# Sums of squared keys: one plain f32 product replaced by a pair of fp32r products

## The chip, the cores and the metric

The kernel runs on all eight cores of one Trainium2 chip. Each core has five engines that run their own instruction streams: TensorE (PE, with its weight loads shown as PEld), VectorE (DVE), ScalarE (ACT), GpSimd (POOL) and SyncE (SP), which here only issues DMA transfers. They wait for each other by semaphores. The metric is the device time of one execution in microseconds (us), taken on the slowest of the eight cores.

## The reference

One transformer block on 512 rows of 2048 numbers. The part that matters here is the attention's keys: they are normalised over each head of 64 columns before the rotary turn.

```python
def rms_norm(x, w):
    y = xf * lax.rsqrt(jnp.mean(xf * xf, axis=-1, keepdims=True) + EPS)
    return (y * w.astype(jnp.float32)).astype(x.dtype)

h = rms_norm(x, norm_w[l])
proj = h @ w_in[l]                       # 2048 -> 6 * 1024: q, k, v, gate, pool input, pool gate
k = rms_norm(k.reshape(B, S, H, 2, d), k_norm_w)      # H = 8, d = 64
q, k = rope_partial(q, cos, sin), rope_partial(k, cos, sin)
# softmax(q k^T) twice per head, their difference times v, a norm, a gate; a pooled branch beside it
x = x + mixed @ w_out[l]
```

Everything is float32. The norm of the keys needs, for each row and each 64-column half head, the sum of the squared keys.

## The kernel before

Each core computes 64 of the 512 output rows, but the keys of all 512 rows, with the rows as the moving side. Weights come from memory as 130 tiles of 512 KB in the order of `ORDER`; the loop of TensorE goes through this list, one tile after the other, and after some tiles it does small jobs that `tasks(n)` places by hand. Kinds of tile: K (16 tiles, keys), Q, P, U, G (projections of the own rows), W and O (pool branch), V, A (attention output). K tiles are spread among the others: four rounds of four K tiles give two heads each.

Two ways of multiplying float32 stand in this kernel. A plain f32 product runs as two MATMUL instructions in the trace. The large key projection instead splits both sides into a high part rounded to fp32r (by ACT: `split_hi`, `split_xt`) and a low part, the remainder (by DVE: `split_lo`), and multiplies hi*hi, lo*hi and hi*lo, each one MATMUL instruction.

The key chain of a round r, heads 2r and 2r+1, each on tiles of 128x1024:

- DVE `k_copy(r)` (L1018) copies the keys out of PSUM into `kn` once the round's fourth K tile is done;
- ACT `k_square(r)` (L714) squares `kn` into `sq`;
- PE `key_sum(h)` (L432) multiplies `sq` with `pair_ones`, a 128x128 constant of two blocks of ones, one plain f32 product for each of the two heads;
- DVE `k_means(r)` (L1025) scales the sums into `sq`; ACT `k_log`, `k_exp` (L718, L724) make the inverse root in `g`; DVE `k_root`, `k_norm` and the rotary steps (L1034 to L1053) finish `kn`; ACT `k_high` and DVE `k_low` split it into `k_hi`, `k_lo`;
- PE `score(h)`, DVE `row_max`, ACT `softmax`, DVE `combine_rows`, PE `attend(h)`, DVE `at_scale`, ACT `at_high`, DVE `at_low` do the attention of the head.

All engines work in program order, so what stands behind a wait is late with it. The order of DVE is written out from L1122 on, that of ACT from L802 on. In round 1 (L1158 to L1179) the query chain (`q_newton`, `q_scale`, `q_rotate`, `q_low`) and the key chain are interleaved on DVE: `k_copy(1)` stands between `q_scale` and `q_rotate`. The heads of round 0 use the queries too, so `score(0)` and `attend(0)` come after round 1's key sums.

Weight tiles go through ten slots (`RAW`) as long as the split rows `xt_hi`, `xt_lo` live; a load waits until the tile ten places before it has been used (L273 to L281). When the last K tile is done (tile 66, `LAST_K`), the place of `xt_hi` becomes sixteen more slots (`e_raw`), and the loads of tiles 76 to 91 wait for that alone (L279). SP issues all loads in order.

Of the kernel before, what the change touches and what calls it, by code (L numbers as in the profile page):

```python
# [5 lines left out]
F32 = mybir.dt.float32  # L6
F32R = mybir.dt.float32r
ALU = mybir.AluOpType
ACT = mybir.ActivationFunctionType
AX_X = mybir.AxisListType.X  # L10

P = 128
CORES = 8
D = 2048
SEQ = 512
# [76 lines left out]
def hybrid_rows(nc, t):  # L92
    with ExitStack() as ctx:
        def sem(name):
            return ctx.enter_context(nc.semaphore(name))
# [6 lines left out]
        def fixed(name, shape, dt=F32, at=None):  # L102
            size = 4
            for n in shape[1:]:
                size *= n
            size = -(-size // 32) * 32
            offset = place[0] if at is None else at
            if at is None:
                place[0] += size
                assert place[0] <= end, (name, place[0])  # L110
            return nc.alloc_sbuf_tensor_at(name, shape, dt, offset=offset), offset

        xt_hi, xt_at = fixed("xt_hi", [P, KT, SEQ], F32R)
        xt_lo, _ = fixed("xt_lo", [P, KT, SEQ], F32R)
        e_raw, _ = fixed("e_raw", [P, E_SLOTS, A], at=xt_at)
        raw, _ = fixed("raw", [P, RAW, A])
        w_hi, w_at = fixed("w_hi", [P, SPLIT, A], F32R)
        w_lo, _ = fixed("w_lo", [P, SPLIT, A], F32R)
        d_whole, d_at = fixed("d_whole", [P, D_SLOTS, G, OWN])
        halo, _ = fixed("halo", [P, D])  # L120
        q_chain, _ = fixed("q_chain", [P, 2, SEQ])
        xt_raw, _ = fixed("xt_raw", [P, XT_SLOTS, SEQ], at=d_at)
        xs_raw, _ = fixed("xs_raw", [P, KT, ST, P], at=w_at)
        own_h, _ = fixed("own_h", [P, KT, OWN])
        at_hi, _ = fixed("at_hi", [P, ST, H, OWN], F32R)
        at_lo, at_lo_at = fixed("at_lo", [P, ST, H, OWN], F32R)
        at_scaled_sb, _ = fixed("at_scaled_sb", [P, ST, H, OWN], at=at_lo_at)
        x_acc, _ = fixed("x_acc", [P, SEQ], at=at_lo_at)
        x_sq, _ = fixed("x_sq", [P, X_SLOTS, SEQ], at=at_lo_at + SEQ * 4)
        x_own, _ = fixed("x_own", [P, A])  # L130
        stack, _ = fixed("stack", [P, 2, NB])
        sq, chain_at = fixed("sq", [P, 2, SEQ])
        g, _ = fixed("g", [P, 2, SEQ])
        kn, _ = fixed("kn", [P, 2, SEQ])
        rot, rot_at = fixed("rot", [P, 2, SEQ])
        halo_sq, _ = fixed("halo_sq", [P, D], at=chain_at)
        o_sb, _ = fixed("o_sb", [P, NB], at=chain_at)
        out_sb, _ = fixed("out_sb", [P, 2, NB], at=chain_at + 4096)
        k_hi, k_at = fixed("k_hi", [P, 2, SEQ], F32R)
        k_lo, _ = fixed("k_lo", [P, 2, SEQ], F32R)  # L140
        xs_hi, _ = fixed("xs_hi", [P, 2, ST, P], F32R, at=k_at)
        xs_lo, _ = fixed("xs_lo", [P, 2, ST, P], F32R, at=k_at + 4096)
        q_hi, q_at = fixed("q_hi", [P, H, P], F32R)
        q_lo, _ = fixed("q_lo", [P, H, P], F32R)
        z_st, _ = fixed("z_st", [P, Z_SLOTS, H, OWN], at=q_at)
        probs, probs_at = fixed("probs", [P, 2, SEQ])
        combine, _ = fixed("combine", [P, 2, OWN])
        diff, _ = fixed("diff", [P, H, OWN])
        eps_row, eps_at = fixed("eps_row", [P, SEQ])
        pool_gate, pool_gate_at = fixed("pool_gate", [P, H, OWN])  # L150
        attn_gate, _ = fixed("attn_gate", [P, H, OWN], at=eps_at)
        gate_t, gate_t_at = fixed("gate_t", [P, H, OWN])
        q_t, _ = fixed("q_turned", [P, SEQ], at=pool_gate_at)
        q_rot, _ = fixed("q_rot", [P, SEQ], at=gate_t_at)
        consts, _ = fixed("consts", [P, C_COLS])
        vecs, _ = fixed("vecs", [P, V_COLS])
        ident_r, _ = fixed("ident_r", [P, P])
        stack_l, _ = fixed("stack_l", [P, OWN])
        lam, _ = fixed("lam", [P, 4, HD], at=rot_at + 4096 - 1024)
        lam_prod, _ = fixed("lam_prod", [P, 2, HD], at=rot_at)  # L160
        small, _ = fixed("small", [P, 64])
        ones, _ = fixed("ones", [P, P], at=probs_at)

        ident = consts[:, C_IDENT:C_IDENT + P]
        stack_i = consts[:, C_STACK:C_STACK + OWN]
        pair_ones = consts[:, C_PAIR:C_PAIR + P]
# [16 lines left out]
        ps = ctx.enter_context(nc.psum_tensor("ps", [P, 8, NB], F32))  # L183
# [11 lines left out]
        def scratch(use):  # L195
            bank = 6 if use in USES[6] else 7
            return bank, USES[bank].index(use)

        consts_in, vecs_in, lam_in = sem("consts_in"), sem("vecs_in"), sem("lam_in")
# [15 lines left out]
        eps_ready = sem("eps_ready")  # L215
        band_done, d_ready = sem("band_done"), sem("d_ready")
        k_copied, k_squared, k_summed = sem("k_copied"), sem("k_squared"), sem("k_summed")
        k_mean, k_rstd = sem("k_mean"), sem("k_rstd")
        k_normed, k_ready, k_hi_ready, k_lo_ready = sem("k_normed"), sem("k_ready"), sem("k_hi_ready"), sem("k_lo_ready")
        scored, max_ready, exp_done, combine_ready = (sem("scored"), sem("max_ready"), sem("exp_done"),  # L220
# [12 lines left out]
        def at(T, j=0):  # L233

            return K_AT[T] + j

        def raw_tile(n):
            return raw[:, SLOT[n], :] if SLOT[n] < RAW else e_raw[:, SLOT[n] - RAW, :]
# [5 lines left out]
        def splits(T):  # L244

            return T + K_STEPS
# [92 lines left out]
        def _(pe):  # L339
            def mm(dst, lhs, rhs, start, stop):  # L340
                return nc.tensor.matmul(dst, lhs, rhs, start=start, stop=stop, skip_group_check=True)  # L341

            def take(use):

                bank, count = scratch(use)
                if count:
                    pe.wait_ge(read_out[bank], count)
                return bank
# [82 lines left out]

            def key_sum(h):  # L432
                bank = take(f"msum{h}")
                pe.wait_ge(consts_in, 16)
                pe.wait_ge(k_squared, h // 2 + 1)
                mm(ps[:, bank, :], pair_ones, sq[:, h % 2, :], True, True).then_inc(k_summed, 1)

            def score(h):
                bank = take(f"s{h}")
# [199 lines left out]
        def _(act):  # L639
# [73 lines left out]

            def k_square(r):  # L714
                act.wait_ge(k_copied, r + 1)
                nc.scalar.activation(sq[:, :, :], kn[:, :, :], ACT.Square).then_inc(k_squared, 1)

            def k_log(r):  # L718
                act.wait_ge(k_mean, 2 * r + 2)
# [170 lines left out]
        def _(dve):  # L890
            steps = [0]

            def chain(ins):
                steps[0] += 1
                ins.then_inc(dve_step, 1)
                dve.wait_ge(dve_step, steps[0])

            tt, ts, stt = nc.vector.tensor_tensor, nc.vector.tensor_scalar, nc.vector.scalar_tensor_tensor

            def split_lo(T):  # L900
                dve.wait_ge(w_hi_ready, splits(T))
                tt(w_lo[:, T % SPLIT, :], raw_tile(at(T)), w_hi[:, T % SPLIT, :].bitcast(F32), ALU.subtract  # L902
                   ).then_inc(w_lo_ready, 1)
# [41 lines left out]
            def x_means():  # L945
                dve.wait_ge(x_summed, 1)
                bank = scratch("xcol")[0]
                ts(ms[:, 0:ST], ps[:, bank, 0:ST], 1.0 / D, EPS, ALU.mult, ALU.add)
                chain(ts(ms[:, ST + 1:NS], ps[:, bank, ST:ST + 1], 1.0 / D, EPS, ALU.mult, ALU.add))
                dve.sem_inc(mean_ready, 1)  # L950
                dve.sem_inc(read_out[bank], 1)
# [45 lines left out]
            def q_scale():  # L997
                chain(tt(q_t[:, :], q_t[:, :], q_g, ALU.mult))
                chain(nc.vector.stream_shuffle(q_rot[:, :], q_t[:, :], ROPE_PARTNER))

            def q_rotate():
                q3 = [b[:, :].rearrange("p (h q) -> p h q", h=H) for b in (q_t, q_rot)]
                chain(tt(q3[0], q3[0], cosq[:, :].unsqueeze(1).to_broadcast([P, H, OWN]), ALU.mult))
                chain(tt(q3[1], q3[1], sinq[:, :].unsqueeze(1).to_broadcast([P, H, OWN]), ALU.mult))
                tt(q_t[:, :], q_t[:, :], q_rot[:, :], ALU.add).then_inc(q_ready, 1)
# [12 lines left out]
            def k_copy(r):  # L1018
                dve.wait_ge(w_used, at(ROUNDS * r + 3) + 1)
                if r:  # L1020
                    dve.wait_ge(k_hi_ready, r)
                nc.vector.tensor_copy(kn[:, :, :], ps[:, K_BANK:K_BANK + 2, :]).then_inc(k_copied, 1)  # L1022
                dve.wait_ge(k_copied, r + 1)

            def k_means(r):  # L1025
                for h in (2 * r, 2 * r + 1):
                    dve.wait_ge(k_summed, h + 1)
                    bank = scratch(f"msum{h}")[0]
                    stt(out=sq[:, h % 2, :], in0=ps[:, bank, :], scalar=1.0 / HD, in1=eps_row[:, :], op0=ALU.mult,  # L1029
                        op1=ALU.add).then_inc(k_mean, 1)  # L1030
                    dve.wait_ge(k_mean, h + 1)
                    dve.sem_inc(read_out[bank], 1)
# [102 lines left out]
            add_squares(KT - 1)  # L1135
            split_lo(4)
            k_copy(0)
            x_means()
            eps_means()
            split_lo(5)  # L1140
# [17 lines left out]
            q_newton()  # L1158
            q_scale()
            k_copy(1)  # L1160
            q_rotate()
            split_lo(9)
            q_low()
# [26 lines left out]
            scale_gate()  # L1190
            split_lo(12)
            k_copy(2)
            split_lo(13)
            k_means(2)
            k_root(2)
            k_norm(2)
# [13 lines left out]
            at_low(4)  # L1210
            at_low(5)
            k_copy(3)
            k_means(3)
            mix_pool()
            k_root(3)
# [126 lines left out]
```

## Time and profile before

| | |
|---|---|
| time, median of 3 runs | 324.21 us (323.86 to 324.39) |
| profiled execution | 321.36 us |
| its span on the slowest core (core 5), first to last instruction | 319.6 us |
| spans of the other cores | 310.2 to 315.7 us |
| PE / DVE / ACT busy | 296.2 (93%) / 142.8 (45%) / 102.4 (32%) us |
| DMA | 79.59 MB, mean 249 GB/s |

The busy shares are means over a kernel whose stages have different limits: reading 93% for PE as "PE bounds everything" would be hasty, since matmul records overlap and a cold clock or a short wait hides in them. So each stage is read by itself: the chain that ended last, then the wait that ended last at each place that the change touches, then the clock and the DMA share of that stretch.

### The profile page before, as it was taken

How to read it: one execution, taken by the hardware profiler on the slowest of the kernel's cores; microseconds unless marked ns; L12 is line 12 of the kernel's file. 1: busy time of each engine (PE TensorE's matmuls, PEld its weight loads, DVE VectorE, ACT ScalarE, POOL GpSimd, SP SyncE). 2: the span in 40 equal slices, each digit the busy share in tenths (PEclk: the TensorE clock that was granted, in tenths of full speed). 3: DMA queues.
4: the chain of work that ended last, by engine and by line, in shares of the span. 5: the costliest groups of instructions: out<-in, count | busy, mean ns of one | idle time of the engine just before them, and what ended most of it. 6: DMA issues, size and time to landing. Idle time of an engine off the chain costs nothing.

```text
span 319.6 us, 3864 instructions; the slowest of 8 cores (310.2 to 319.6 us)
## 1 busy us (share of the span) xinstructions
PE 296.2 (93%) x1500; PEld 182.6 (57%) x1500; DVE 142.8 (45%) x214; ACT 102.4 (32%) x160; POOL 16.1 (5%) x23
## 2 busy tenths in 40 slices
PE   3979999994899799999999999978799999999996
PEld 2557674563446466675765864324277777777331
DVE  1489914287395952315673203773133333331100
ACT  3597511415543132374343112323411111110200
POOL 3265200000000000000000000000000000000000
PEclk9979999997999889999999999999699999999999
DMA  6999999995657828375485686999999999999001
GB/s 158 306 333 322 314 291 315 332 327 218 233 147 227 246 87 250 135 255 186 161 266 178 199 231 189 295 344 332 344 348 343 297 332 344 338 339 310 25 22 44
DMA packets 23153, 79.59 MB, mean 249 GB/s; under 512 B 2704, under 2 KB 3344, under 8 KB 22544
## 3 DMA queue, kind: packets, MB, share of 16 engines
q1 hardware_dynamic: 23136, 79.36, 76.7%
q8 instruction: 12, 0.20, 0.3%
q14 instruction: 5, 0.04, 0.0%
HBM read 78.82 MB, written 0.52 MB: 248 GB/s over the span
## 4 chain that ended last, share of the span: by engine, by line
PE 73%; DMA 12%; DVE 7%; ACT 4%; SPq 2%; issue 1%; DVEq 0%; ACTq 0%
PE ps L341 73%; DMA e_raw<-in_w_tiles 7%; DMA raw<-in_w_tiles 5%; SPq L293 1%; ACT halo_sq L675 1%; SPq L286 1%; DVE sq L1029 0%; DVE q_lo L1011 0%; DVE rot L1044 0%; DVE rot L983 0%; DVE kn L1040 0%; DVE kn L1022 0%; DVE g L984 0%; DVE small L1062 0%; ACT w_hi L653 0%
## 5 line engine op out<-in xcount | busy, mean ns | idle before, releaser
L341 PE MATMUL ps<-xt_hi,w_hi 128*128 128x512 f32 x128 | 43.8, 425 | 7.2 <-ACT w_hi L659 4.5
L341 PE MATMUL ps<-xt_lo,w_hi 128*128 128x512 f32 x128 | 41.6, 407 | 0.1
L341 PE MATMUL ps<-raw,own_h 128*64 128x512 f32 x168 | 41.6, 612 | 0.0
L341 PE MATMUL ps<-xt_hi,w_lo 128*128 128x512 f32 x128 | 41.0, 402 | 0.0
L341 PEld LDWEIGHTS ps<-xt_hi,w_hi 128*128 128x128 f32 x128 | 24.0, 199 | 20.6 <-issue 11.3
L1114 DVE TENSOR_SCALAR z_st<-ps,vecs 128x512 f32<-128x512 f32 x16 | 12.0, 751 | 47.7 <-PE ps L341 47.7
L902 DVE TENSOR_TENSOR w_lo<-raw,w_hi 128x1024 fp32r<-128x1024 f32 x15 | 18.4, 1223 | 30.4 <-ACT w_hi L653 30.4
L341 PEld LDWEIGHTS ps<-xt_lo,w_hi 128*128 128x128 f32 x128 | 25.2, 198 | 6.4 <-DVE xt_lo L913 0.8
L341 PEld LDWEIGHTS ps<-xt_hi,w_lo 128*128 128x128 f32 x128 | 25.2, 197 | 5.7
L341 PE MATMUL ps<-at_hi,xs_hi 128*128 128x512 f32 x64 | 27.5, 430 | 0.0
L782 ACT CAST xs_hi<-xs_raw 128x512 fp32r<-128x512 f32 x16 | 9.8, 620 | 50.2 <-PE ps L341 49.1
L341 PE MATMUL ps<-at_lo,xs_hi 128*128 128x512 f32 x64 | 25.8, 403 | 0.0
L653 ACT CAST w_hi<-raw 128x1024 fp32r<-128x1024 f32 x15 | 15.7, 1048 | 23.7 <-DMA raw<-in_w_tiles 23.7
L341 PEld LDWEIGHTS ps<-raw,own_h 128*64 128x64 f32 x168 | 10.4, 139 | 19.6 <-issue 18.7
L341 PE MATMUL ps<-e_raw,gate_t 128*64 128x512 f32 x64 | 17.3, 651 | 3.3 <-DMA e_raw<-in_w_tiles 3.2
L341 PE MATMUL ps<-at_hi,xs_lo 128*128 128x512 f32 x64 | 17.1, 389 | 0.0
L341 PE MATMUL ps<-raw,d_whole 128*64 128x256 f32 x128 | 16.5, 389 | 0.0
L341 PEld LDWEIGHTS ps<-at_hi,xs_hi 128*128 128x128 f32 x64 | 12.5, 196 | 6.2 <-DVE z_st L1114 2.4
L268 POOL TENSOR_SCALAR own_h<-xt_raw,vecs 128x64 f32<-128x64 f32 x16 | 13.9, 874 | 17.2 <-DMA xt_raw<-in_x_cols 17.1
L913 DVE SCALAR_TENSOR_TENSOR xt_lo<-xt_raw,vecs,xt_hi 128x512 fp32r<-128x512 f32 x16 | 12.0, 753 | 4.6 <-ACT xt_hi L663 4.6
L341 PEld LDWEIGHTS ps<-at_lo,xs_hi 128*128 128x128 f32 x64 | 12.6, 197 | 2.3
L341 PEld LDWEIGHTS ps<-at_hi,xs_lo 128*128 128x128 f32 x64 | 12.0, 188 | 2.5
(143 smaller groups left out, 340.0 us busy)
## 6 DMA issues: line engine op xcount, KB each, us to landing
raw<-in_w_tiles SPq DMA_DIRECT2D x95, 512.0 KB, 8.9
e_raw<-in_w_tiles SPq DMA_DIRECT2D x34, 512.0 KB, 18.2
xt_raw<-in_x_cols SPq DMA_DIRECT2D x16, 256.0 KB, 9.1
xs_raw<-in_x_slices SPq DMA_DIRECT2D x4, 1024.0 KB, 22.6
halo<-in_x_halo SPq DMA_DIRECT2D x1, 640.0 KB, 15.7
raw<-in_w_first SPq DMA_DIRECT2D x4, 128.0 KB, 5.8
consts<-in_consts SPq DMA_DIRECT2D x1, 512.0 KB, 14.9
x_own<-in_x_own SPq DMA_DIRECT2D x1, 512.0 KB, 22.5
```

What stands on the lines that cost most here:

```text
L268: nc.gpsimd.tensor_scalar(own_h[:, k, :], xt_raw[:, k % XT_SLOTS, 0:OWN], nw[:, k:k + 1], None, ALU.mult).then_inc(own_h_ready, 1)
L286: sp.dma_start(raw[:, 0, cols], t["w_first"][i]).then_inc(piece_in[i], 16)
L293: sp.dma_start(xt_raw[:, k % XT_SLOTS, :], t["x_cols"][k]).then_inc(xt_in[k % XT_SLOTS], 16)
L341: return nc.tensor.matmul(dst, lhs, rhs, start=start, stop=stop, skip_group_check=True)
L653: nc.scalar.copy(w_hi[:, T % SPLIT, :], raw_tile(n)).then_inc(w_hi_ready, 1)
L675: nc.scalar.activation(halo_sq[0:HROWS, :], halo[0:HROWS, :], ACT.Square, accum_out=ss[0:HROWS, ST:ST + 1]).then_inc(halo_squared, 1)
L782: nc.scalar.copy(xs_hi[:, k % 2], xs_raw[:, k]).then_inc(xs_hi_ready, 1)
L902: tt(w_lo[:, T % SPLIT, :], raw_tile(at(T)), w_hi[:, T % SPLIT, :].bitcast(F32), ALU.subtract).then_inc(w_lo_ready, 1)
L913: stt(out=xt_lo[:, k, :], in0=xt_raw[:, k % XT_SLOTS, :], scalar=nw[:, k:k + 1], in1=xt_hi[:, k, :].bitcast(F32), op0=ALU.mult, op1=ALU.su ...
L1114: ts(z_st[:, k % Z_SLOTS], turned_bank(Z_BANK[k % 2]), nw[:, k:k + 1], None, ALU.mult).then_inc(z_ready, 1)
```

## The change

The square of a key is kept as a high part rounded to fp32r and a low part in place of one f32 number. ACT now writes its square as fp32r (`sq_hi`, in the place of `g`). DVE computes the same square in f32 (`sq`) and subtracts the high part; the remainder is `sq_lo`, fp32r, in the place of `sq`. The constant of ones is copied once into an fp32r tile (`pair_r`). Each `key_sum` then does two fp32r products that add up in PSUM, in place of one f32 product. `k_squares(r)` stands right behind `k_copy(r)` in DVE's order in every round, `pair_copy()` once, behind the first.

```diff
-        g, _ = fixed("g", [P, 2, SEQ])
+        g, g_at = fixed("g", [P, 2, SEQ])
+        sq_hi, _ = fixed("sq_hi", [P, 2, SEQ], F32R, at=g_at)
+        sq_lo, _ = fixed("sq_lo", [P, 2, SEQ], F32R, at=chain_at)
...
+        pair_r, _ = fixed("pair_r", [P, P], F32R)
...
             def key_sum(h):
                 bank = take(f"msum{h}")
-                pe.wait_ge(consts_in, 16)
-                pe.wait_ge(k_squared, h // 2 + 1)
-                mm(ps[:, bank, :], pair_ones, sq[:, h % 2, :], True, True).then_inc(k_summed, 1)
+                pe.wait_ge(pair_copied, 1)
+                pe.wait_ge(k_sq_hi, h // 2 + 1)
+                mm(ps[:, bank, :], pair_r[:, :], sq_hi[:, h % 2, :], True, False)
+                pe.wait_ge(k_sq_lo, h // 2 + 1)
+                mm(ps[:, bank, :], pair_r[:, :], sq_lo[:, h % 2, :], False, True).then_inc(k_summed, 1)
...
             def k_square(r):
                 act.wait_ge(k_copied, r + 1)
-                nc.scalar.activation(sq[:, :, :], kn[:, :, :], ACT.Square).then_inc(k_squared, 1)
+                nc.scalar.activation(sq_hi[:, :, :], kn[:, :, :], ACT.Square).then_inc(k_sq_hi, 1)
...
+            def pair_copy():
+                dve.wait_ge(consts_in, 16)
+                nc.vector.tensor_copy(pair_r[:, :], pair_ones).then_inc(pair_copied, 1)
+
+            def k_squares(r):
+
+                tt(sq[:, :, :], kn[:, :, :], kn[:, :, :], ALU.mult).then_inc(k_squared, 1)
+                dve.wait_ge(k_squared, r + 1)
+                dve.wait_ge(k_sq_hi, r + 1)
+                tt(sq_lo[:, :, :], sq[:, :, :], sq_hi[:, :, :].bitcast(F32), ALU.subtract).then_inc(k_sq_lo, 1)
...
             k_copy(0)
+            k_squares(0)
+            pair_copy()
             x_means()
...
             k_copy(1)
+            k_squares(1)
             q_rotate()
...
             k_copy(2)
+            k_squares(2)
             split_lo(13)
...
             k_copy(3)
+            k_squares(3)
             k_means(3)
```

## Rows read from the trace of the kernel before

**Rows 1.** Chain that ended last, in order of time: start, us, engine and line.

```profile
90.20 1.24 DVE kn L1022
...
91.46 0.70 DVE q_turned L1003
...
108.27 96.57 PE ps L341 x497
204.84 23.21 DMA e_raw<-in_w_tiles
...
228.10 71.38 PE ps L341 x474
```

**Rows 2.** Windows, core 5: stretch, length, PE busy, granted clock, DMA share, GB/s.

```profile
48.00:72.00 24.00, 23.88 (x100) 1.00 1.01 325
...
148.00:194.00 46.00, 46.00 (x244) 1.00 0.64 206
...
192.00:194.00 2.00, 2.00 (x13) 1.00 0.28 98
```

**Rows 3.** Timeline of PE (start, us): key sums, an fp32r tile, scores, what follows each.

```profile
48.63 1.98 PE L341 MATMUL ps<-sq,consts 128*128 128x512 f32 x4
...
50.54 3.65 PE L341 MATMUL ps<-raw,own_h 128*64 128x512 f32 x16
...
54.13 0.74 PE L341 MATMUL ps<-xt_hi,w_hi 128*128 128x512 f32 x2
...
59.83 4.51 PE L341 MATMUL ps<-raw,own_h 128*64 128x512 f32 x20
...
119.16 0.50 PE L341 MATMUL ps<-k_hi,q_hi 128*128 128x512 f32 x1
...
120.76 1.08 PE L341 MATMUL ps<-raw,own_h 128*64 128x512 f32 x4
```

**Rows 4.** Tile kn, its instructions: count, ns min/median/max, first and last start.

```profile
L1022 DVE COPY kn<-ps x4: 1217/1222/1225, 39.2 to 193.6; 128x1024 f32<-128x1024 f32 x4
L716 ACT ACTIVATE sq<-kn x4: 1059/1059/1060, 40.4 to 194.8; 128x1024 f32<-128x1024 f32 x4
L1040 DVE TENSOR_TENSOR kn<-kn,g x4: 1225/1226/1226, 67.3 to 204.8; 128x1024 f32<-128x1024 f32 x4
```

**Rows 5.** Timeline, round 0 and the stall of PE behind it.

```profile
50.72 1.23 DVE L902 TENSOR_TENSOR w_lo<-raw,w_hi 128x1024 fp32r<-128x1024 f32 x1 [7.43 <-ACT w_hi L653]
...
60.54 1.04 ACT L653 CAST w_hi<-raw 128x1024 fp32r<-128x1024 f32 x1 [9.85 <-DMA raw<-in_w_tiles]
...
76.22 2.08 PE L341 MATMUL ps<-ident_r,stack 128*128 128x128 f32 x8 [4.33 <-ACT stack L688]
...
77.79 1.05 ACT L653 CAST w_hi<-raw 128x1024 fp32r<-128x1024 f32 x1 [1.62 <-DMA raw<-in_w_tiles]
```

**Rows 6.** Timeline, round 1: key sums, and the first attention of a head.

```profile
92.66 1.95 PE L341 MATMUL ps<-sq,consts 128*128 128x512 f32 x4
...
108.27 1.97 PE L341 MATMUL ps<-combine,probs 128*128 128x64 f32 x16 [1.65 <-DVE combine L1069]
```

**Rows 7.** Timeline, round 2.

```profile
144.61 1.22 DVE L1022 COPY kn<-ps 128x1024 f32<-128x1024 f32 x1
...
148.69 1.22 DVE L902 TENSOR_TENSOR w_lo<-raw,w_hi 128x1024 fp32r<-128x1024 f32 x1 [2.86 <-ACT w_hi L653]
148.73 1.88 PE L341 MATMUL ps<-sq,consts 128*128 128x512 f32 x4
```

**Rows 8.** Timeline, round 3, and the loads that the last K tile releases.

```profile
193.55 9.03 SPq L281 DMA_DIRECT2D e_raw<-in_w_tiles  x13
...
196.18 1.98 PE L341 MATMUL ps<-sq,consts 128*128 128x512 f32 x4
```

**Rows 9.** Windows as in rows 2, behind the first attention: core 0, then core 5.

```profile
110.00:124.00 14.00, 14.00 (x67) 1.00 0.66 202
...
110.00:124.00 14.00, 14.00 (x54) 0.88 0.52 149
```

More of the change, by code:

```diff
@@ L217, in hybrid_rows @@
         k_copied, k_squared, k_summed = sem("k_copied"), sem("k_squared"), sem("k_summed")
+        pair_copied, k_sq_hi, k_sq_lo = sem("pair_copied"), sem("k_sq_hi"), sem("k_sq_lo")
         k_mean, k_rstd = sem("k_mean"), sem("k_rstd")
```

## The prediction, made before the change was run

> **What bounds the kernel now.** Three views, in this order. The chain that ended last shows where time is lost for good: PE alone from 108.27 us for 96.57 us, then a transfer until 228.06, then PE again to near the end [rows 1]. Before 108.27 it isn't PE: from 90.20 the chain runs through DVE's and ACT's work on keys and queries, and `k_copy(1)` and, 0.02 us behind it, the first instruction of `q_rotate` (L1003) are links of it. The windows then say what limits each stretch. From 48 to 72 us the DMA share is 1.01: the transfers are full, and whoever waits for a weight there waits for bandwidth. From 148 to 194 the share is 0.64 and PE is busy without a gap at full clock: PE sets the pace. From 192 to 194 the transfers run nearly dry, at 0.28 [rows 2]. Last, the timeline at the four places where key sums stand, read for the idle time in brackets.
>
> So a microsecond of PE saved, or of DVE added, has a different worth in each round. That decides this change.
>
> **What a key sum saves on PE.** Two heads take from 48.63 to 50.54, 1.91 us, as four MATMUL instructions; the three other blocks follow the same pattern. For fp32r products the K tile of 24 runs from 54.13 to 59.83, 5.70 us, and the six of two scores from 119.16 to 120.76, 1.60 us [rows 3]. The difference gives (5.70 - 1.60) / 18 = 0.228 us for one and 1.60 - 6 x 0.228 = 0.23 for going in and out of such a block. Four of them: 4 x 0.228 + 0.23 = 1.14 us. A round saves 1.91 - 1.14 = 0.77 us of PE, four rounds 3.1. The product with `pair_r` itself is not in the trace; it has the shape and kind of those counted, and I take 0.228. The bounds are that and the f32 price, which saves nothing.
>
> **What DVE pays.** Each round adds two TENSOR_TENSOR over 128x1024, the square and the subtraction. The nearest row is L1040 at 1.226 us [rows 4]. With 0.02 us between dependent instructions, as in rows 1, that is 2 x (1.23 + 0.02) = 2.50 us. The subtraction also waits for ACT's square, which takes 1.06 us from the end of `k_copy` and so is done before DVE's own product: the wait costs nothing. Behind the two instructions everything later on DVE is queued. Bounds: 2.1 us, if each cost only what ACT's pass costs (2 x 1.06), and 2.5; I take 2.50, the row of the same engine and operation. ACT's work keeps its length; it writes another type, as in its fp32r casts.
>
> **Round 0: nothing gained, nothing lost.** `k_copy(0)` starts at 39.2 [rows 4], so both passes end at 39.2 + 1.22 + 2.50 = 42.9. `pair_copy` has an eighth of `k_copy`'s columns and costs less than its 1.22 us. It waits for the constants, which the old key sum needed as well; behind that wait stand `x_means`, `eps_means` and `split_lo(5)`. All of this is hidden by the 7.43 us that DVE idled before 50.72 [rows 5], and the key sum is only due at 48.63; without that cover the key sums would be late by what exceeds 48.63 - 42.9 = 5.7 us. PE gains 0.77 us here, but it doesn't keep it: the next stall, 4.33 us before 76.22, waits for ACT's `stack` copy, and ACT in turn had waited 9.85 us for a weight tile at 60.54 and waits 1.62 us for another at 77.79 [rows 5]. These tiles come over transfers that are full [rows 2]. PE that arrives earlier waits longer. Bounds: 0 if those landings stay, 0.77 if they follow PE's releases of slots; I take 0, since a share of 1.01 leaves no room to land earlier.
>
> **Round 1: all of DVE's time is paid.** `k_squares(1)` goes in at 91.44, between two links of the chain [rows 1]. Everything behind it, `q_rotate`, `q_low`, `k_means(1)`, root, norm, row maxima and `combine`, moves by 2.50 us: DVE waits in this stretch only for ACT answers to its own work, which move too. PE's `attend(0)` has already waited 1.65 us for `combine` when it starts at 108.27 [rows 6], so its start moves by the full 2.50, to 110.77. The key sum at 92.66 must now wait for the low part, ready at 91.44 + 2.50 = 93.94; then three or four products follow and its end moves from 94.55 to about 94.8. That saves nothing, and this doesn't matter, since PE waits at 108.27 anyway. PE's idle time there grows from 1.65 to about 4 us. K tiles, loads and slots behind it move along.
>
> **Round 2: PE's saving counts.** `k_copy(2)` at 144.61, both passes done at 145.83 + 2.50 = 148.33. They fit in the 2.86 us in which DVE waited for ACT before 148.69, and the low part is there 0.4 us before the key sum at 148.73 [rows 7]. All of it follows PE by the same distance as before, so the shift from round 1 doesn't spoil this. PE is the limit from 108 to 194 [rows 1, 2], so 0.77 us is kept. The margin is thin: were DVE 0.5 us later, PE would lose part.
>
> **Round 3: about nothing.** The last K tile ends at 193.5; the copy at 193.6 gives the low part at 193.6 + 1.22 + 2.50 = 197.3, and the key sum that started at 196.18 now waits for it and ends some 0.1 us later than before, at 198.2 [rows 4, 8]. Rotary work and scores are late by 0.1 to 0.2 us, hidden by the transfers that the chain shows until 228.06 [rows 1].
>
> **The end.** The loads into `e_raw` start at 193.55, the moment the last K tile is done [rows 8], out of a queue that had run nearly dry [rows 2]. So the landing at 228.06 and all of PE's 71 us behind it move with the last K tile: 2.50 - 0.77 = +1.73 us. The slowest core's span goes from 319.6 to 321.3, and the profiled execution from 321.36 to 323.1. The median of the timed runs stands 2.85 us above that execution, and I carry the difference over: 324.21 + 1.73 = **325.9 us**.
>
> **Rivals.**
>
> *The clock falls too.* Behind its 1.65 us wait, core 5 ran the stretch 110 to 124 at a granted clock of 0.88, which is part of it at the lower level (1.2 GHz); 14.00 x 0.12 = 1.7 us lost. Core 0 ran the same stretch at 1.00 [rows 9]. With a wait of 4 us more cores may fall to the lower level just as PE becomes the limit. Price: 1.73 + 1.7 = 3.4 us, 327.6. For: the longer wait. Against: the slowest core has paid this already, and the other cores, at 315.7 and below, would with 3.4 more still end before it; it decides only where the slowest core is one that had kept its clock. The Trainium skill (TensorE: Matmul & The Clock Gate, "HAM oscillation — how this bites in real kernels") says the same of long waits: PE is throttled again and the next tile starts cold. Core 5's window agrees, core 0's shows that a wait of this kernel's present length needn't do it.
>
> *PE's saving is kept and DVE's passes are free: faster.* DVE is idle more than half the time, PE carries the chain. If round 1 too had 2.5 us of room, 4 x 0.77 = 3.1 us would come back: 321.1. It decides if `combine` could be 2.5 us later without PE's noticing. Rounds 0 and 2 speak for it [rows 5, 7]; the 1.65 us wait against it [rows 6].
>
> *The transfers hide it.* If the landing at 228.06 hung on bandwidth alone, a last K tile 1.73 us later would change nothing: 324.2. For: full transfers behind 200 us. Against: 0.28 just before the release.
>
> *The fp32r pair is no cheaper than f32.* Then only DVE's 2.50 is left: 326.7. The 0.228 us speaks against it.
>
> **How the numbers follow.** Chances: the forecast 0.56, clock 0.16, faster 0.12, transfers 0.11, no cheaper 0.05. The forecast's own range is 325.1 (round 0's saving kept as well: +0.96) to 326.7 (round 2's saving lost: +2.50). A measurement of this kernel tells about 0.2%, 0.65 us, from no change. Faster: 0.12 and a little of the transfers' case, 0.13. Same: the rest of that and the forecast's low edge, 0.12. Slower: 0.75. The range from 323.6 to 328.0 leaves out the faster rival and the end of the clock's, about 0.17.
>
> **What would show it.** Right: PE's wait for `combine` before `attend(0)` near 4 us; `attend(0)` later by 2.5; the key sums of rounds 0 and 2 near 1.14 us long, those of rounds 1 and 3 with a gap for the low part; the stall before the query's turn longer by 0.8; the last K tile later by about 1.7. Wrong: `attend(0)` at its old time, a weight landing earlier with PE in round 0, a gap in round 2's key sum, or a landing at 228 that stays.

## The result, and the profile after

The changed kernel is slower: 327.05 us (median of 4 runs, 325.91 to 327.72) against 324.03 for the kernel before, a ratio of 1.010 with a 95% interval of 1.0053 to 1.0147, or +3.0 us (1.7 to 4.8). The forecast was +1.73 us. Measured once more with eleven runs, in the experiments, the change costs 1.0068 (1.0037 to 1.0099), +2.2 us (1.2 to 3.2). Runs, and cores of a profile, that a disturbance slowed whatever the kernel are left out of every comparison, which leaves some kernels below with as few as three runs. The profiled execution after took 325.91 us, and its slowest core spanned 324.1.

The chain that ended last, core 1 of the changed kernel (columns as in rows 1):

```profile
94.03 1.24 DVE kn L1028
95.29 1.24 DVE sq L1037
96.55 1.23 DVE sq_lo L1040
97.77 0.61 DVE q_turned L1009
...
114.48 86.94 PE ps L345 x440
201.45 1.24 DVE kn L1028
202.71 1.24 DVE sq L1037
203.97 1.24 DVE sq_lo L1040
205.25 7.27 PE ps L345 x34
212.53 22.34 DMA e_raw<-in_w_tiles
234.91 69.11 PE ps L345 x474
```

Between `k_copy(1)` and `q_rotate`, where [rows 1] had two links 0.02 us apart, two new links stand: 95.29 to 97.77 is 2.48 us. In round 3 the same three DVE instructions are links of the chain too, so the low part there is late for PE.

The timeline of the same core (start, us, idle before in brackets), round 1, then rounds 2 and 3:

```profile
96.59 0.50 PE L345 MATMUL ps<-sq_hi,pair_r 128*128 128x512 f32 x1
97.83 0.50 PE L345 MATMUL ps<-sq_lo,pair_r 128*128 128x512 f32 x1 [0.73 <-DVE sq_lo L1040]
...
98.72 1.08 PE L345 MATMUL ps<-raw,own_h 128*64 128x512 f32 x4
...
114.48 3.65 PE L345 MATMUL ps<-combine,probs 128*128 128x64 f32 x16 [3.65 <-DVE combine L1086]
...
156.45 1.13 PE L345 MATMUL ps<-consts,halo 80*128 80x256 f32 x4
157.23 0.59 PE L345 MATMUL ps<-sq_hi,pair_r 128*128 128x512 f32 x1
...
158.44 0.87 PE L345 MATMUL ps<-raw,d_whole 128*64 128x256 f32 x6
...
204.08 0.50 PE L345 MATMUL ps<-sq_hi,pair_r 128*128 128x512 f32 x1
205.25 0.51 PE L345 MATMUL ps<-sq_lo,pair_r 128*128 128x512 f32 x1 [0.68 <-DVE sq_lo L1040]
```

Read against [rows 6]: PE's wait for `combine` grew from 1.65 to 3.65 us, where the forecast had about 4. What the forecast's sum did not have is the other number in that line: the same 16 products took 3.65 us instead of 1.97. Round 2's key sums run through without a gap, 158.44 - 157.23 = 1.21 us. In rounds 1 and 3 PE waits for the low part, 0.73 and 0.68 us.

Windows of that core (columns as in rows 2):

```profile
32.00:41.00 9.00, 9.00 (x35) 0.81 1.02 306
...
66.00:76.00 10.00, 10.00 (x40) 0.81 0.99 302
110.00:124.00 14.00, 10.35 (x36) 0.63 0.57 150
148.00:194.00 46.00, 46.00 (x255) 1.00 0.65 201
215.00:226.00 11.00, 9.74 (x38) 0.81 1.01 330
```

Two things differ from before. Behind the wait, 110 to 124 us ran at 0.63, where [rows 9] show 0.88 and 1.00. And three stretches ran at 0.81, which the kernel before does not show. Which of the two the change causes is the first question to the experiments.

### The profile page after: what moved, and what is told of

It is laid out like the page before. It is cut to its first block, busy times and chain, and to the rows that moved or that the text cites. A ratio compares the mean times of both kernels' runs of the same rounds, so it can differ in the third digit from the quotient of the medians.

```text
span 324.1 us, 3874 instructions; the slowest of 8 cores (319.8 to 324.1 us)
## 1 busy us (share of the span) xinstructions
PE 300.2 (93%) x1500; PEld 187.4 (58%) x1500; DVE 152.9 (47%) x223; ACT 102.4 (32%) x160; POOL 15.7 (5%) x23
## 4 chain that ended last, share of the span: by engine, by line
PE 75%; DMA 11%; DVE 7%; ACT 3%; SPq 2%; issue 1%; DVEq 0%; ACTq 0%
PE ps L345 75%; DMA e_raw<-in_w_tiles 7%; DMA raw<-in_w_tiles 4%; DVE sq L1037 1%; DVE kn L1028 1%; DVE sq_lo L1040 1%; SPq L297 1%; ACT halo_sq L681 1%; SPq L290 1%; DVE sq L1046 0%; DVE q_lo L1017 0%; DVE rot L1061 0%; DVE g L990 0%; DVE rot L989 0%; DVE kn L1057 0%
## 5 line engine op out<-in xcount | busy, mean ns | idle before, releaser
L345 PE MATMUL ps<-xt_hi,w_hi 128*128 128x512 f32 x128 | 45.5, 439 | 8.0 <-ACT w_hi L665 4.9
L345 PE MATMUL ps<-raw,own_h 128*64 128x512 f32 x168 | 43.4, 635 | 0.0
L345 PE MATMUL ps<-xt_lo,w_hi 128*128 128x512 f32 x128 | 43.1, 420 | 0.1
L345 PE MATMUL ps<-xt_hi,w_lo 128*128 128x512 f32 x128 | 42.5, 415 | 0.0
L345 PEld LDWEIGHTS ps<-xt_hi,w_hi 128*128 128x128 f32 x128 | 25.5, 210 | 22.5 <-issue 12.7
L345 PEld LDWEIGHTS ps<-xt_lo,w_hi 128*128 128x128 f32 x128 | 26.4, 207 | 6.8 <-DVE xt_lo L919 0.8
L345 PEld LDWEIGHTS ps<-xt_hi,w_lo 128*128 128x128 f32 x128 | 26.1, 204 | 5.9
L345 PE MATMUL ps<-at_hi,xs_hi 128*128 128x512 f32 x64 | 26.6, 416 | 0.0
L345 PE MATMUL ps<-at_lo,xs_hi 128*128 128x512 f32 x64 | 25.1, 392 | 0.0
```

## Experiments

The theory: the change adds 2.4 us in round 1, saves 0.8 in round 2, and its longer wait puts every core's clock down behind it. Each kernel was timed beside the kernel before, on the same chip. The table stands ahead of the single runs, since they are read against each other. Its steps are means over the cores of a profile. "DVE" is the time from the start of `k_copy(1)` to `attend(0)`, "clock" from there to `k_copy(2)`, "PE" from there to `k_copy(3)`. "Steps" is the sum of the three less that of the kernel before, 18.08 + 35.50 + 48.95 = 102.53; the 35.50 is the mean of four profiles with the old wait and no filler (35.14, 35.75, 35.55, 35.55). "Span" is the change of the mean span over all cores, against the kernel before.

```
kernel          wait       DVE    clock   PE     steps  span   ratio of time (95%)
before_again    1.5-1.7    18.08  35.75   48.94  +0.2   -0.0   1.0006 (0.9973-1.0038)
after_again     3.7        20.45  37.58   48.15  +3.7   +3.5   1.0068 (1.0037-1.0099)
only_r1         3.7        20.45  37.25   48.95  +4.1   +4.0   1.0106 (1.0063-1.0149)
only_r0         1.6-1.7    18.06  35.55   48.95   0.0   -0.4   0.9990 (0.9956-1.0024)
r1_plain        1.6-1.7    18.07  35.55   48.15  -0.8   -1.3   0.9947 (0.9918-0.9977)
pe_busy         0.3        20.50  34.75   48.15  +0.9   +0.5   0.9962 (0.9935-0.9989)
before_busy     0          18.12  34.75   48.95  -0.7   -1.0   0.9925 (0.9895-0.9955)
reorder_pairs2  0.9        17.71  34.74   48.15  -1.9   -2.6   0.9894 (0.9816-0.9972)
reorder_before  0          16.49  34.74   48.94  -2.4   -2.6   0.9880 (0.9823-0.9938)
reorder_plain   0          16.46  34.75   48.16  -3.2   -3.2   0.9872 (0.9827-0.9917)
reorder_r2      0          16.50  34.75   48.15  -3.1   -3.5   0.9877 (0.9827-0.9927)
```

Three numbers explain every row within 0.7 us. The time of a run is that of its slowest core, and can move by another amount than the mean.

**before_again**: the kernel before, unchanged.

> The kernel before, run a second time. The profiles of before and of the change differ by more than the change can do: in the profile of the change all cores show a granted clock of 0.81 from about 30 to 45 us, 64 to 76 us and 213 to 230 us, in that of before none, and the first two of these stretches lie mostly ahead of round 1. Theory A (the 0.81 stretches belong to the execution, not to the change): a second profile of before shows them too, k_copy(1) then starts on the mean of the cores 2 to 3 us later than the 90.3 us of the first profile, and the time stays at 324. Rival B (the change brings them): the second profile of before has none and k_copy(1) stays at 90.3 us. In both, 34.7 us from attend(0) to k_copy(2) on most cores and 48.95 us from k_copy(2) to k_copy(3).

1.0006. No stretch at 0.81 showed, as rival B has it, though `k_copy(1)` starts at 91.65 us on the mean, between the two expectations. That alone leaves open whether the stretches belong to the change or to its first measurement; the next runs of changed kernels decide.

**after_again**: the changed kernel, unchanged.

> The change, run a second time, beside the others and with more runs of before. Theory A (the loss is round 1's 2.4 us of DVE work on the chain, the lower clock behind the wait that it lengthens, less 0.8 us in round 2): no stretch at 0.81 ahead of round 1, k_copy(1) on the mean of the cores at 90 to 92 us, attend(0) 20.45 us behind it, then 36.3 to 38.8 us to k_copy(2), and a time 2.6 to 3.2 us above before. Rival B (part of the loss lies ahead of round 1): k_copy(1) at 93 us again.

Core 2 of this run, first its windows (columns as above):

```profile
112.00:114.00 2.00, 1.50 (x14) 0.99 1.11 342
114.00:116.00 2.00, 2.00 (x8) 0.50 0.64 240
116.00:118.00 2.00, 2.00 (x7) 0.66 0.01 2
118.00:120.00 2.00, 2.00 (x10) 1.00 0.00 0
```

and its timeline of PE over the same stretch:

```profile
106.02 2.79 PE L345 MATMUL ps<-raw,own_h 128*64 128x512 f32 x12
112.50 2.33 PE L345 MATMUL ps<-combine,probs 128*128 128x64 f32 x16 [3.69 <-DVE combine L1086]
114.59 1.20 PE L345 MATMUL ps<-xt_hi,w_hi 128*128 128x512 f32 x2
...
117.80 0.63 PE L345 MATMUL ps<-xt_lo,w_hi 128*128 128x512 f32 x2
```

Behind the 3.69 us wait PE starts at full clock, is halved to the lower level (1.2 GHz) from about 114 us, and is back by 118: the same pair of fp32r products takes 1.20 us and then 0.63. The stretches at 0.81 are gone, so the change does not cause them. The time is still 2.2 us above the kernel before; 2.6 to 3.2 was expected. All eight cores are longer behind the wait, from 36.3 to 38.8 us, where 34.75 is the figure at full clock; of the kernel before, two cores are so in one profile and three in the other.

**only_r1** and **r1_plain**: the change in round 1 alone, and in the other three.

```diff
+PAIR = (1,)            # only_r1; r1_plain: (0, 2, 3)
...
 def key_sum(h):
     bank = take(f"msum{h}")
...
+    r = h // 2
+    if r in PAIR:          # the two fp32r products, as in the change
...
+    else:
+        pe.wait_ge(consts_in, 16)
+        pe.wait_ge(k_sq_plain, r + 1 - nth(r))
+        mm(ps[:, bank, :], pair_ones, sq[:, h % 2, :], True, True).then_inc(k_summed, 1)
```

`nth(r)` counts the rounds up to `r` that have pairs. ACT's square and DVE's two passes follow the same condition; `pair_copy()` stays.

> Pairs of fp32r products in round 1 alone; rounds 0, 2 and 3 square and sum as in the kernel before. Theory A (the loss is DVE's two passes in round 1 and what the longer wait does to the clock; round 2 gives 0.8 us back): attend(0) comes 20.4 us after k_copy(1) as with the change, against 18.1 before; k_copy(2) to k_copy(3) is back at 48.95 us; the time is 0.8 us above the change, near 327.8. Rival B (the loss is spread over the rounds, by work that DVE does in rounds 0, 2 and 3 too): clearly below the change, 325 or less.

> Pairs in rounds 0, 2 and 3, and round 1 squares and sums as in the kernel before. Theory A: attend(0) 18.1 us after k_copy(1), its wait back at 1.6 us, k_copy(2) to k_copy(3) 48.15 us, and the time 0.8 us below before: 323.2. Rival B (the pairs cost time in every round): between before and the change, 325 to 326.

`only_r1` has the whole loss (1.0106), and `r1_plain` is faster than the kernel before (0.9947). That `only_r1` is slower than the change, as expected, shows in its step to `k_copy(3)` (48.95 against 48.15); the intervals of the two ratios overlap. The loss is all in round 1, and it is two things: +2.37 us of DVE and 1.75 us of clock (37.25 against 35.50). `r1_plain` was expected at -0.8 us and measured -1.7 (-0.7 to -2.6). The expected value is inside; of the 1.3 us on the mean span, 0.8 is round 2 and the rest lies outside the three steps.

**pe_busy**: the change, with 14 fp32r products ahead of `attend(0)` whose results are thrown away.

```diff
+def keep_busy(count):
+    for _ in range(count):
+        mm(ps[:, 4, :], xt_hi[:, 0, 0:P], xt_hi[:, 0, :], True, True)
...
 if n == at(8, 4):
+    keep_busy(14)
     attend(0)
```

> The change, and ahead of attend(0) 14 fp32r products of 128x512 into a PSUM bank that is free at that time, whose result is thrown away; they take 14 x 0.228 = 3.2 us, within the wait of 3.3 to 3.7 us. The wait for combine is then filled, its end is not moved. Theory A (1.6 to 4.1 us of the loss behind attend(0) are matrix work at the lower clock, called forth by the idle time): attend(0) to k_copy(2) falls from 37.5 us on the mean of the cores to 34.8, and the time by 2 to 2.7 us, to 324.5 to 325. Rival B (the time behind attend(0) is lost for another reason, or the clock doesn't heed such products): 37.5 us as before and 327.

The timeline of PE, core 7 of `pe_busy`:

```profile
110.05 3.47 PE L345 MATMUL ps<-xt_hi 128*128 128x512 f32 x14
113.84 1.97 PE L345 MATMUL ps<-combine,probs 128*128 128x64 f32 x16 [0.32 <-DVE combine L1091]
115.62 0.71 PE L345 MATMUL ps<-xt_hi,w_hi 128*128 128x512 f32 x2
```

PE gains no useful work and waits for `combine` as long as before, only busily. Yet the 16 products are back at 1.97 us, the first pair at 0.71 instead of 1.20, the granted clock of this core from 108 to 124 us is 1.00, and all eight cores take 34.75 us to `k_copy(2)`. DVE's chain is as long as in the change (20.50), and so is the rest of PE's work in this step. So the 2.8 us between 37.55, the mean of the change's two profiles, and 34.75 are the clock. The ratio is 0.9962, 1.06% or 3.4 us below `after_again`, with some 1.3 us either way by the two intervals; 2.0 to 2.7 was expected. The Trainium skill (TensorE: Matmul & The Clock Gate, "HAM oscillation — how this bites in real kernels") tells that a long wait for the next tile throttles PE again, so that this tile starts cold. These traces agree that the lower level follows the wait, with 1.20 us against 0.71 for the same pair; but core 2 of `after_again` did not start cold, it began its work at 0.99 and fell within it.

**before_busy**: the same in the kernel before, with 6 products.

> The kernel before with 6 fp32r products ahead of attend(0), thrown away, 1.37 us of its 1.65 us wait. Theory A (already the wait of 1.6 us costs some cores the clock): 34.75 us from attend(0) to k_copy(2) on all cores, where the kernel before has 34.7 on five or six of eight and 36.3 to 38.0 on the rest, and a time up to 1 us below before. Rival B (only waits as long as the change's matter): cores at 36.3 to 38 us remain and the time is that of before within 0.2%.

The timeline of PE, core 2 of `before_busy`:

```profile
108.26 1.65 PE L341 MATMUL ps<-xt_hi 128*128 128x512 f32 x6
109.91 1.97 PE L341 MATMUL ps<-combine,probs 128*128 128x64 f32 x16
```

The wait of 1.65 us is covered, all eight cores take 34.75 us, and the time falls by 2.4 us (1.4 to 3.4); up to 1 was expected. The mean span falls by 1.0, close to the 35.50 - 34.75 = 0.75 of the step. The gap between 1.0 and 2.4 is the metric: in the kernel before only some cores lose their clock, 1.6 or 3.2 us each, and one such core among eight can set the time. The spans bear this out. The slowest core stands 3.6 us above the mean of the eight over 69 runs of the kernel before, and 2.5 in `before_busy`, where no core loses its clock. It is 2.6 in `after_again`, where all of them do.

**only_r0**: the change in round 0 alone, `PAIR = (0,)`.

> Pairs in round 0 alone, rounds 1 to 3 as in the kernel before. Theory A (PE's 0.8 us there is lost in the wait for the stack copy, since ACT waits for transfers that are full): the key sums take 1.14 us in place of 1.91, the wait for the stack copy is 0.8 us longer, k_copy(1) stays at 90 to 92 us and the time that of before, within 0.2%. Rival B (loads follow PE and land earlier): k_copy(1) and the time 0.8 us earlier.

The timeline of PE, core 4 of `only_r0`:

```profile
49.34 0.50 PE L351 MATMUL ps<-sq_hi,pair_r 128*128 128x512 f32 x1
...
50.47 3.65 PE L351 MATMUL ps<-raw,own_h 128*64 128x512 f32 x16
```

50.47 - 49.34 = 1.13 us, where [rows 3] had 1.91. The time does not change (0.9990). PE's wait for `stack` ahead of the query's turn, as in [rows 5], takes it back: on the mean of eight cores it is 3.5 to 4.0 us in the six profiles with plain products in round 0 and 4.3 to 4.8 in seven with pairs there, 0.8 more. The eighth, the first profile of the change with its stretches at 0.81, has 2.5.

**The order of DVE's work.** If the chain through DVE is what counts, then DVE's idle time inside it is worth more than the key sums. `reorder_pairs`, with the whole change, moves `k_means(1)` ahead of `split_lo(9)` and `q_low`:

```diff
 q_rotate()
+k_means(1)
 split_lo(9)
 q_low()
-k_means(1)
 k_root(1)
```

`reorder_plain` is the move with `PAIR = (0, 2, 3)`, `reorder_r2` with `(2,)`, `reorder_before` the move with no pairs at all; `reorder_pairs2` is `reorder_pairs` again, of which there is one time to use, 317.12 us.

> The change with one move in DVE's order of round 1: k_means(1) stands ahead of split_lo(9) and q_low, not behind them. DVE does the same work; split_lo(9) and q_low fall into the 3.3 us in which it waits for ACT's log, exponential and square. Theory A (place and not amount of DVE's work sets the price): the chain loses 1.23 + 1.41 us, so attend(0) comes 17.8 us after k_copy(1), against 20.45 with the change and 18.07 before; its wait is near 1.2 us; the time is 0.8 to 1.3 us below before. Rival B (the two added passes cost DVE's time wherever they stand): 20.4 us and the change's time.

> The same move, with pairs in rounds 0, 2 and 3 and round 1 as before. Theory A: combine is ready before PE arrives, attend(0) comes 16.4 us after k_copy(1) with no wait, no core falls to the lower clock behind it (34.75 us to k_copy(2) on all), round 2 keeps its 0.8 us: 1.65 + 0.8 + about 1.0 of clock, 3.4 us below before. Rival B (another chain, the queries or the transfers, holds PE instead): 1 to 2 us below before, like the kernel with round 1 as before and no move (1.4 to 1.7).

> The change with k_means(1) moved ahead of split_lo(9) and q_low, a second time, since the first gave one usable time (317.1 us). Theory A: attend(0) 17.7 us after k_copy(1), wait 0.9 us, and a time 0.8 to 1.3 us below before (0.25 to 0.4%). Rival B: the change's time, 0.7 to 1.0% above before.

> The kernel before with the move alone and no pairs: what of the 3.8 us of the fastest kernel so far is the move's, what the pairs'. Theory A: no wait for combine, 34.75 us from attend(0) to k_copy(2) on all cores, 48.95 us from k_copy(2) to k_copy(3); 1.65 + about 1.0 of clock, 2.6 us below before; the pairs' share of the fastest is the 0.8 us of round 2. Rival B: the gain needs the pairs (time within 0.3% of before).

> The move, and pairs in round 2 alone. Theory A (pairs pay only where PE sets the pace and DVE has room, which is round 2): as fast as the kernel with the move and pairs in rounds 0, 2 and 3, 3.4 to 3.8 us below before, and 48.15 us from k_copy(2) to k_copy(3). Rival B (rounds 0 and 3 contribute): 0.8 us or more slower than that kernel.

The timeline of DVE, core 7 of `reorder_r2`:

```profile
98.23 0.69 DVE L1062 SCALAR_TENSOR_TENSOR sq<-ps,eps_row 128x512 f32<-128x512 f32 x1 [0.17 <-PE ps L351]
99.06 1.23 DVE L923 TENSOR_TENSOR w_lo<-raw,w_hi 128x1024 fp32r<-128x1024 f32 x1
100.21 1.40 DVE L1032 TENSOR_TENSOR q_lo<-q_turned,q_hi 64x512 fp32r<-64x512 f32 x2
102.31 1.23 DVE L1004 SCALAR_TENSOR_TENSOR rot<-rot,sq 128x1024 f32<-128x1024 f32 x1 [0.70 <-ACT rot L747]
```

and the chain that ended last on that core:

```profile
82.87 27.32 PE ps L351 x96
110.20 94.78 PE ps L351 x499
204.98 22.05 DMA e_raw<-in_w_tiles
227.07 69.09 PE ps L351 x474
```

The means are ready at 98.92, and ACT computes its roots while DVE does the weight's low part and the query's, from 99.06 to 101.61. With the whole change this brings `combine` forward by 20.45 - 17.71 = 2.74 us. Without round 1's pairs it is ready before PE wants it, no wait is left, and the links through DVE and ACT have gone from the chain. `reorder_before`, without any pair, gains 1.2% by this (-3.9 us). With the pairs of round 1 (`reorder_pairs2`) a wait of 0.9 us comes back, and -3.4 us are left, from three runs (-0.9 to -5.9). `reorder_r2` takes 316.8 us and `reorder_plain` 317.2, which beats both kernels; the mean span of `reorder_r2` is 0.9 us below that of `reorder_before`, the 0.8 us of round 2, though their ratios can't be told apart. By its own step the move is worth 18.08 - 16.49 = 1.6 us there; the rest is that with the wait the clock's loss goes too. That is where the expectations fell short. `reorder_pairs` was put at -0.8 to -1.3 us, which leaves the clock as in the kernel before, but behind 0.9 us of wait nine of ten cores kept full clock. `reorder_plain` and `reorder_before` came out 0.7 and 1.3 us better than expected; `reorder_r2`, put at -3.4 to -3.8 us, came to -4.0 (-2.3 to -5.6).

## Why the prediction was right or wrong

**Direction and the two large terms: right.** DVE's two passes in round 1 cost 2.37 us on the mean of the cores (20.45 against 18.08); 2.50 was forecast. The two links in the chain take 2.48 us; the tenth between comes at their end. `q_rotate` does not read the low part, and on DVE's timeline its first instruction starts at 97.69 us, before the subtraction ends at 97.78, where the forecast had put a gap of 0.02 us behind it. So 97.69 - 95.29 = 2.40 us are added there. Round 2 keeps 0.80 us; 0.77 was forecast. In part that is luck. The forecast gave all four plain blocks the 1.91 us of round 0, but in round 2 the block takes 1.81, from 148.73 [rows 7] to 150.54. The lines of PE before and behind it there, core 5 of the kernel before:

```profile
147.76 1.13 PE L341 MATMUL ps<-consts,halo 80*128 80x256 f32 x4
...
150.54 1.08 PE L341 MATMUL ps<-raw,d_whole 128*64 128x256 f32 x8
```

With the pairs it takes 1.21 us and not 1.14, so the block itself saves 0.60. The other 0.19 us were in no forecast: the block starts 148.73 - 147.76 = 0.97 us behind the start of the `halo` products in the kernel before, and 157.23 - 156.45 = 0.78 us behind it with the pairs. In round 0 the block takes 1.13 us, as forecast. The sum 2.37 - 0.80 = 1.57 stands for the +1.73.

**Round 0: right; round 3: not resolved.** Round 0's saving is spent in the wait for `stack`. Round 3's gap of 0.68 us is there. From `k_copy(3)` to the last instruction it is 121.7 to 123.1 us on the mean of the cores in the seven profiles with plain products in round 3, and 122.1 to 122.8 in five with pairs there, so an effect of 0.1 or 0.2 us is neither shown nor excluded.

**The step that failed: the clock, put at nothing.** The forecast took [rows 9] as showing that a wait of this length needn't cost the clock, and left the loss to a rival with a chance of 0.16, at 1.7 us. It is part of the change's price: 37.55 less 35.50, some 2.0 us on the mean of the cores, all eight of which pay it behind 3.3 to 3.7 us of wait. `only_r1` shows it come with round 1's passes, `pe_busy` shows it go with the wait while they stay. The sum on the mean is then +2.37 + 2.0 - 0.8 = +3.6 us, and the mean span rose by 3.5 in the repeat.

**What the forecast argued against that rival was half right.** It said that the slowest core had paid already. In the time of the slowest core the loss is indeed smaller: +2.2 us in the repeat, where the mean rose by 3.5, so about 0.6 of the 2.0 us reach the metric (2.2 - 1.57), give or take the 1.0 us of the interval. That the repeat lands so near +1.73 is in part luck: the sum lacked 2.0 us, and by these figures the metric of the slowest core hid some 1.4 of them. The first measurement, +3.0, is nearer to the rival's 3.4 than to the forecast. But its four runs had a mean granted clock of 0.953, the eleven later ones 0.971, and its profile is the one with the stretches at 0.81, which probably took part of the 3.0 us. On the other hand the kernel before stood at 324.03 us in that comparison and at 321.0 to 321.8 in the later ones, for a reason that no trace shows. That 327.05 lies 1.15 us above the forecast is therefore in part the clock behind the wait, and how much of it is that can't be told from these runs.

**The other rivals** fall: the landing at 228.06 moved with the last K tile (it came 34.5 us behind `k_copy(3)` before and 33.4 after, on the slowest core of each), the pair is cheaper (1.13 for 1.91 us), and `combine` had no room in round 1. The forecast read one thing past the row there: in [rows 1] the transfer that lands at 228.06 starts at 204.84, behind PE's work after the last K tile, and not at 193.55. That work moves with the tile, so the sum is not touched.

## What to carry to other kernels

Price an instruction by the chain at the place where it stands, not by its engine's share: the same two passes of an engine that is busy 47% cost nothing that could be measured in three rounds and 2.4 us in the fourth. Before adding to such a chain, look for the waits inside it and for work that can stand in them; here one moved line was worth 3.9 us. And a wait ahead of matrix work is worth more than its length, since the products behind it may run at half clock; where eight cores are timed by the slowest, a loss that hits only some of them, other ones in each profile, can cost more than it does on the mean: 2.4 us of time here for 1.0 of mean span.

## What the hardware showed that was not expected

- Behind a wait of 1.54 to 1.66 us and the 16 products of 64 columns, two or three of eight cores fell to the lower clock level, at a price of 1.6 or 3.2 us; behind 3.3 to 3.7 us all eight did. With 0.9 us one of the ten cores compared fell, with 0.3 or none no core did.
- Products that nobody reads keep the clock: all eight cores took 34.75 us behind them in `pe_busy` and `before_busy`, and the kernel before gains 2.4 us from six of them.
- In the first profile of the changed kernel all eight cores ran the first of the three stretches shown for core 1 at a granted clock of 0.81, and the other two at 0.81 to 0.92; none of the other thirteen profiles has such short stretches on all eight cores. The Trainium skill (TensorE: Matmul & The Clock Gate, "Seeing it yourself") describes a limiter that takes a die to 13/16 of its clock, 0.81, when three of its cores run dense products. The level agrees, the condition does not: with the same work no core of `after_again` spent any time at 0.81, and in `reorder_pairs2` cores 2 and 3 stood at 0.81 for 159 us while cores 0 and 1 of the same die kept 1.00. What decides it stays open.
